# The final RMSNorm at the end of a fused encoder block: last squares, factor and output scaling rearranged over the engines

## What was changed

- For the second half, the ones-matmul sums the squares of blocks 13, 14 and 15 one by one (`ONES_LAST`), and GpSimd adds only blocks 1 to 12; the first half is as before.
- Squares go round six buffers (the two of tE, tS and tD each) instead of the two of tE.
- The second half's factor is written by two Exp from the same logarithm: one into bank 0, which VectorE reads, one into SF, which GpSimd reads; the copy is gone there.
- ScalarE multiplies the second half's blocks for GpSimd (2, 5, 8, 11, 14) by the gain right after their squares, and block 15 of the first half ahead of the second half's factor.

```diff
+        SQB = [tE[0], tE[1], tS[0], tS[1], tD[0], tD[1]]
+        ONES_LAST = (1, 3)
+        def sqb(h, b):
+            return SQB[((NB - 1) * h + b - 1) % 6]
...
+        LAST_FACTOR = 0
...
         def final_sum(pe, h):
-            pe.wait_ge(GD.h, GD.at("sqf", h, NB - 2))
+            k = ONES_LAST[h]
+            pe.wait_ge(GD.h, GD.at("sqf", h, NB - 1 - k))
             ones_sum(pe, bank(6 + h), SF[:, h, :], True, False)
-            pe.wait_ge(AD.h, AD.at("sqf", h, NB - 1))
-            ones_sum(pe, bank(6 + h), tE[TE["sqf", h, NB - 1]], False, True).then_inc(
-                MM.h, MM.up("sqf", h, NB - 1))
+            for b in range(NB - k, NB):
+                pe.wait_ge(AD.h, AD.at("sqf", h, b))
+                ones_sum(pe, bank(6 + h), sqb(h, b), False, b == NB - 1).then_inc(MM.h, MM.up("sqf", h, b))
...
         def final_vector(v, h, b):
-            v.wait_ge(AD.h, AD.at("SF", h))
+            v.wait_ge(AD.h, AD.at("rf" if h else "SF", h))
-            v.scalar_tensor_tensor(out=x, in0=x, scalar=PW(GF + b), in1=bank(6 + h), op0=ALU.mult,
+            v.scalar_tensor_tensor(out=x, in0=x, scalar=PW(GF + b), in1=bank(LAST_FACTOR if h else 6), op0=ALU.mult,
                                    op1=ALU.mult).then_inc(VD.h, VD.up("out", h, b))
...
         def last_square(a, h, b):
             a.wait_ge(VD.h, VD.at("dl", h, b))
...
-            te_free(a, "sqf", h, b)
-            a.activation(out=tE[TE["sqf", h, b]], in_=x1v[:, h, b, :], func=AF.Square).then_inc(
-                AD.h, AD.up("sqf", h, b))
+                i = (NB - 1) * h + b - 1 - 6
+                if i >= 0:
+                    was = divmod(i, NB - 1)
+                    was = (was[0], was[1] + 1)
+                    if was[1] >= NB - ONES_LAST[was[0]]:
+                        a.wait_ge(MM.h, MM.at("sqf", *was))
+                    else:
+                        a.wait_ge(GD.h, GD.at("sqf", *was))
+                a.activation(out=sqb(h, b), in_=x, func=AF.Square).then_inc(AD.h, AD.up("sqf", h, b))
+            if h == 1 and b in FINAL_GPSIMD[1]:
+                a.wait_ge(AD.h, AD.at("sqf", h, b))
+                final_gain(a, h, b)

         def final_factor(a, h):
             B = bank(6 + h)
             a.wait_ge(MM.h, MM.at("sqf", h, NB - 1))
             a.activation(out=B, in_=B, func=AF.Ln, scale=1.0 / D, bias=EPS).then_inc(AD.h, AD.up("lnf", h))
             a.wait_ge(AD.h, AD.at("lnf", h))
...
+            if h == 0:
+                a.activation(out=B, in_=B, func=AF.Exp, scale=-0.5).then_inc(AD.h, AD.up("rf", h))
+                a.wait_ge(AD.h, AD.at("rf", h))
+                a.copy(out=SF[:, h, :], in_=B).then_inc(AD.h, AD.up("SF", h))
+            else:
+                a.wait_ge(VD.h, VD.at("dl", 1, NB - 1))
+                a.activation(out=bank(LAST_FACTOR), in_=B, func=AF.Exp, scale=-0.5).then_inc(AD.h, AD.up("rf", h))
+                a.activation(out=SF[:, h, :], in_=B, func=AF.Exp, scale=-0.5).then_inc(AD.h, AD.up("SF", h))
...
                 if b >= 2:
                     final_gain(a, 0, b - 2)
+            final_gain(a, 0, NB - 2)
+            final_gain(a, 0, NB - 1)
             final_factor(a, 1)
-            final_gain(a, 0, NB - 1)
-            for b in range(NB):
-                final_gain(a, 1, b)
...
         def add_last_square(g, h, b):
-            if 0 < b < NB - 1:
+            if 0 < b < NB - ONES_LAST[h]:
```

More of the change, by code:

```diff
@@ L408, in build @@
         ring += [("sc2", h, b) for h in (1, 0) for b in range(3, NB, 4)]
-        ring += [("sqf", h, b) for h in range(2) for b in range(1, NB)]
         TE = {k: i % 2 for i, k in enumerate(ring)}
         TE_BEFORE = {k: ring[i - 2] if i > 1 else None for i, k in enumerate(ring)}
+        SQB = [tE[0], tE[1], tS[0], tS[1], tD[0], tD[1]]
+        ONES_LAST = (1, 3)
+        def sqb(h, b):
+            return SQB[((NB - 1) * h + b - 1) % 6]
         def te_free(act, *key):
@@ L417, in te_free @@
                 return
-            if was[0] == "cv" or was == ("sqf", 0, NB - 1):
-                sig = VD if was[0] == "cv" else MM
-            elif was in (("sq2", 1, NB - 1),):
+            if was[0] == "cv":
+                sig = VD
+            elif was == ("sq2", 1, NB - 1):
                 sig = MM
@@ L423, in te_free @@
                 sig = GD
-            name = {"sc1": "sc1", "cv": "cv_ew", "sq2": "sq2", "sc2": "sc2", "sqf": "sqf"}[was[0]]
+            name = {"sc1": "sc1", "cv": "cv_ew", "sq2": "sq2", "sc2": "sc2"}[was[0]]
             act.wait_ge(sig.h, sig.at(name, *was[1:]))
@@ L1536, in last_square @@
             a.wait_ge(VD.h, VD.at("dl", h, b))
+            x = x1v[:, h, b, :]
             if b == 0:
-                a.activation(out=SF[:, h, :], in_=x1v[:, h, b, :], func=AF.Square).then_inc(AD.h, AD.up("sqf", h, b))
-                return
-            te_free(a, "sqf", h, b)
-            a.activation(out=tE[TE["sqf", h, b]], in_=x1v[:, h, b, :], func=AF.Square).then_inc(
-                AD.h, AD.up("sqf", h, b))
+                a.activation(out=SF[:, h, :], in_=x, func=AF.Square).then_inc(AD.h, AD.up("sqf", h, b))
+            else:
[11 more added lines that the diff above has]
+                final_gain(a, h, b)
         def final_factor(a, h):
@@ L1548, in final_factor @@
             a.wait_ge(AD.h, AD.at("lnf", h))
-            a.activation(out=B, in_=B, func=AF.Exp, scale=-0.5).then_inc(AD.h, AD.up("rf", h))
-            a.wait_ge(AD.h, AD.at("rf", h))
-            a.copy(out=SF[:, h, :], in_=B).then_inc(AD.h, AD.up("SF", h))
+            if h == 0:
+                a.activation(out=B, in_=B, func=AF.Exp, scale=-0.5).then_inc(AD.h, AD.up("rf", h))
+                a.wait_ge(AD.h, AD.at("rf", h))
+                a.copy(out=SF[:, h, :], in_=B).then_inc(AD.h, AD.up("SF", h))
+            else:
+                a.wait_ge(VD.h, VD.at("dl", 1, NB - 1))
+                a.activation(out=bank(LAST_FACTOR), in_=B, func=AF.Exp, scale=-0.5).then_inc(AD.h, AD.up("rf", h))
+                a.activation(out=SF[:, h, :], in_=B, func=AF.Exp, scale=-0.5).then_inc(AD.h, AD.up("SF", h))
         def final_gain(a, h, b):
@@ L1686, in add_last_square @@
                     g.wait_ge(GD.h, GD.at("sqf", h, b - 1))
-                g.tensor_tensor(out=SF[:, h, :], in0=SF[:, h, :], in1=tE[TE["sqf", h, b]], op=ALU.add).then_inc(
+                g.tensor_tensor(out=SF[:, h, :], in0=SF[:, h, :], in1=sqb(h, b), op=ALU.add).then_inc(
                     GD.h, GD.up("sqf", h, b))
```

## The computation

```python
def rmsnorm(x, g):
    xf = x.astype(jnp.float32)
    y = xf * lax.rsqrt(jnp.mean(xf * xf, axis=-1, keepdims=True) + EPS)
    return (y * g.astype(jnp.float32)).astype(x.dtype)

    # one layer: D_MODEL 2048, D_FF 5632, 4 x 2048 tokens, float32
    h = rmsnorm(x, norm1_g[l])
    ...   # input projection, gated convolution, pooling mixer, gated merge
    x = x + merged @ w_o[l]
    h2 = rmsnorm(x, norm2_g[l])
    x = x + swiglu(h2, w_ffn_gate[l], w_ffn_up[l], w_ffn_down[l])
return rmsnorm(x, final_g)
```

## Where the time went without the edit

| | before |
|---|---|
| median of 3 runs | 1493.7 us |
| profiled execution, own time | 1492.66 us |
| its span, slowest core | 1491.1 us |
| spans of the 8 cores | 1486.4 to 1491.1 us |
| PE busy | 1433.1 us (96%) |
| DVE busy | 1074.8 us (72%) |
| ACT busy | 288.3 us (19%) |
| POOL busy | 275.8 us (18%) |
| DMA, mean over the span | 96 GB/s |
| last row of the timeline, end of the store issues | 1486.5 us |

### One profiled run, no edit

One profiled execution on the slowest core, in us unless ns is written; L12 is line 12 of the kernel. 1 busy time (PEld: TensorE's weight loads), 2 busy tenths in 40 slices (PEclk: granted clock), 3 DMA queues, 4 the chain that ended last, 5 costly groups with the idle time before them and its releaser, 6 DMA issues.

```text
span 1491.1 us, 22073 instructions; the slowest of 8 cores (1486.4 to 1491.1 us)
## 1 busy us (share of the span) xinstructions
PE 1433.1 (96%) x6862; PEld 643.8 (43%) x6862; DVE 1074.8 (72%) x1674; ACT 288.3 (19%) x474; POOL 275.8 (18%) x287
## 2 busy tenths in 40 slices
PE   8999999999999999999999999999999999999994
PEld 3444444344444444444444344434443444344441
DVE  4877788766677768476767976697669866976454
ACT  3611101222111223330011011101110111011143
POOL 0200000000000046520000420042003200320065
PEclk9999999999999999999999999999999999999997
DMA  9944356556655596534444444444544455445525
GB/s 233 169 67 75 57 78 98 78 75 85 92 83 77 79 254 127 93 57 85 85 85 85 86 85 85 85 85 81 90 85 79 80 90 91 74 80 90 89 59 205
DMA packets 26175, 143.18 MB, mean 96 GB/s; under 512 B 3024, under 2 KB 3280, under 8 KB 11472
## 3 DMA queue, kind: packets, MB, share of 16 engines
q0 software_dynamic: 17568, 116.40, 48.2%
q1 hardware_dynamic: 8496, 25.37, 5.1%
HBM read 249.77 MB, written 8.39 MB: 173 GB/s over the span
## 4 chain that ended last, share of the span: by engine, by line
PE 87%; DVE 5%; issue 4%; ACT 2%; DMA 1%; POOL 0%; DVEq 0%; POOLq 0%; SPq 0%; ACTq 0%
PE ps L475 85%; PE ps L497 1%; DMA arena<-x_t 1%; DVE arena L979 1%; DVE arena L923 1%; DVE arena L867 1%; DVE arena L1061 1%; DVE arena L1131 1%; ACT arena L1392 0%; ACT arena L1576 0%; DVE arena L818 0%; POOL arena L1708 0%; DVE arena L886 0%; DVE arena L1067 0%; ACT arena L1556 0%
## 5 line engine op out<-in xcount | busy, mean ns | idle before, releaser
L475 PE MATMUL ps<-arena 128*128 128x512 bf16 x6384 | 1393.0, 380 | 28.9 <-DVE arena L1061 11.2
L475 PEld LDWEIGHTS ps<-arena 128*128 128x128 bf16 x6384 | 620.0, 98 | 799.5 <-issue 69.7
L867 DVE TENSOR_TENSOR arena<-arena 128x1024 bf16<-128x1024 bf16 x450 | 318.6, 734 | 6.6 <-DMA arena<-wpack 3.9
L1649 POOL DMA_DIRECT2D arena<-wpack x105 | 56.9, 542 | 809.1 <-PE ps L475 789.2
L979 DVE TENSOR_TENSOR arena<-ps,arena 128x512 f32<-128x512 f32 x192 | 128.0, 684 | 45.3 <-PE ps L475 28.6
L1086 DVE TENSOR_TENSOR arena<-arena,ps 128x512 f32<-128x512 f32 x106 | 72.6, 685 | 83.8 <-PE ps L475 83.6
L1460 ACT COPY arena<-ps 128x512 f32<-128x512 f32 x106 | 61.7, 582 | 360.3 <-PE ps L475 354.6
L1061 DVE TENSOR_TENSOR arena<-ps,arena 128x512 f32<-128x512 f32 x106 | 72.7, 686 | 41.7 <-PE ps L475 36.2
L1067 DVE TENSOR_TENSOR arena<-ps,arena 128x512 f32<-128x512 f32 x106 | 72.9, 687 | 19.1 <-PE ps L475 17.2
L1009 DVE TENSOR_TENSOR arena<-ps,arena 128x512 f32<-128x512 f32 x63 | 43.5, 690 | 48.4 <-PE ps L475 48.4
L1698 POOL TENSOR_TENSOR arena<-arena 128x512 f32<-128x512 f32 x40 | 56.6, 1415 | 86.9 <-DVE arena L1061 68.7
(11 more groups left out here) (101 smaller groups left out, 590.3 us busy)
## 6 DMA issues: line engine op xcount, KB each, us to landing
arena<-wpack POOLq DMA_DIRECT2D x106, 1024.0 KB, 9.7
arena<-x_t SPq DMA_DIRECT2D x8, 1024.0 KB, 15.2
arena<-x_t SPq DMA_DIRECT2D x16, 512.0 KB, 14.5
out<-arena SPq DMA_DIRECT2D x32, 256.0 KB, 2.8
arena<-wpack POOLq DMA_DIRECT2D x16, 320.0 KB, 5.2
arena<-x_t SPq DMA_DIRECT2D x1, 128.0 KB, 2.6
prm<-sparams SPq DMA_DIRECT2D x1, 64.0 KB, 2.6
pos_sb<-pos SPq DMA_DIRECT2D x1, 8.0 KB, 11.8
```

The lines of the kernel that those rows point to most:

```text
L475: ins = pe.matmul(out, lhs(k), rhs(k), start=(k == first), stop=(k == last), skip_group_check=True)
L867: v.tensor_tensor(out=weight(n, name), in0=q[a], in1=q[c], op=op).then_inc(VD.h, VD.up("w", n, i))
L1649: g.dma_start(out=ba(RAW[wslot(n)], sz), in_=wpack[:, off:off + sz]).then_inc(LW[wslot(n)].h, LW[wslot(n)].up(n))
```

## Forecast, written ahead of the run

TensorE was taken to bound the kernel until its last down-projection matmul, then the stores; a first store about 3.6 us earlier and one block fewer (0.74 us) sum to 4.3 us, giving 1489.4 us, between 1487.3 and 1492.0.

## Timing with the edit

Run time stayed within half a per cent, down by 0.28%.

The changed kernel takes 1489.63 us against 1493.48 us (medians), 3.85 us less. The ratio of the executions is 0.9972 with a 95% interval of 0.9962 to 0.9982, which is 2.7 to 5.7 us; one execution of eight on each side ran slow (1735 and 1757 us) and is left out of it. The profiled execution took 1488.8 us, and its spans go from 1484.0 to 1487.3 us over the cores (before: 1486.4 to 1491.1).

What follows compares the result with a forecast made beforehand.

Steps and rivals of the forecast that it cites:

- from there the stores bind: Behind the last down-projection matmul: from the second half's first store, 17 blocks of 262 KB leave at about 354 GB/s.
- The sum that followed: At the stores: first second-half store issued about 3.6 us earlier, one block fewer (0.74 us); together 4.3 us, 0.3%.
- The forecast had 1.6 us: Behind the last matmul: four ones-sums of about 0.95 us follow at once and end at 1470.0, 1.6 us earlier.
- mere insurance: Second half's scaling: VectorE and GpSimd deliver 16 blocks in some 7.5 us, DMA needs 11.8, so prescaled blocks are only insurance.
- the forecast counted 0.7 us for it: Behind the ones-sums: VectorE starts after two ScalarE steps instead of three, another 0.7 us; first block ready about 1472.2.
- The block that leaves the stream of stores: Store stream: the first half's block 15 is scaled and stored earlier, so one block fewer, 0.74 us, stands in it.
- The rival: First half's sum: extra squares buffers and gains crowd ScalarE or GpSimd, TensorE waits; about 1495 us, no separate chance given.
- the last stores held up at the end: Kernel's end, part of the 1495 us case: the eight cores' last stores are held by memory, not their start.

## Afterwards

### Why the predicted time was right and its account of the end was not

The forecast was 1489.4 us, a gain of 4.3 us, reasoned from the stores: they were said to bind behind the last matmul, and the change to start their stream sooner and to take one block out of it. The measured median is 1489.63, 3.85 us less than before. The interval of the gain is 3 us wide, so that the forecast hit within 0.2 us is luck; that it lies near has a reason in part, as it counted one of two paths that end nearly together.

"Tail" is the time from a core's own last down-projection matmul to the end of its span, as a median of the eight cores. A ones-sum is a matmul with a matrix of ones, which sums one block of squares over the partitions. "The factor" is what ScalarE makes of that sum and by which all blocks are scaled.

**The main cause.** What set the size of the gain is GpSimd's path: it finishes its last scaled block 3.61 us sooner behind the last matmul (15.33 before, 11.72 after), while the stores, nearly tied with it before, gained more. In the changed kernel the span ends with the DRAIN, the closing instruction of GpSimd's queue. It ends 9.1 us after GpSimd's last scaled block, 0.86 us later than the last store's landing. In the kernel before, the two ends nearly coincided (24.38 and 24.13 us behind a core's last matmul), and now they are 20.81 and 19.95. The tail of the eight cores fell by 3.64 us, from 24.64 to 21.00. With four idle GpSimd multiplies added behind everything, which no store waits for, the tail grew by 4.73 us while the stores ended where they did. With two of GpSimd's blocks moved to VectorE it fell by 1.06 us, down to the end of the stores.

**The step that failed** is "from there the stores bind": the forecast took the end of the stores as the end of the kernel and had no term for GpSimd's close. The sum that followed was right about the stores: they were to end 4.3 us sooner and did so by 4.18 us. But 0.5 us of that is not in the tail, because GpSimd's path, which was not counted, gained only 3.6. The time came out right since both paths were tied before and the change shortens both by nearly the same; nothing in the forecast saw to that.

**What the 3.61 us consist of**, all on GpSimd's path:

- The sum over the partitions ends 1.70 us sooner (5.13 to 3.43 us behind the last matmul). With one square instead of three given to TensorE the tail was 1.80 us longer. On the three cores whose clock stayed at its upper level (granted 1.00 of 2.4 GHz) until the sum was done, it ended at 4.71 to 4.74 us before, so 1.3 us of this is the idle gap less two more ones-sums, and the other 0.4 us at the median is the lower clock, which came with the gap on the other five. The forecast had 1.6 us by two misses against each other. It halved the 1.88 us of two ones-sums to 0.95 us each, but the records overlap: they start 0.43 us apart and last 0.59, so four sums in a row take 3.60 us and not 3.8, of which 0.16 overlap the last matmul. And it read the sum before on the slowest core, where it ended at 5.46 us, late by the clock.
- GpSimd's first block starts 2.11 us behind the sum instead of 2.79. With the five gains put back behind the factor alone it was 2.66 and the tail 0.57 us longer. So the gain applied by ScalarE ahead of the factor gives 0.55 us of this; the other 0.13 us remain for the second exponential in the copy's place, which does not wait for the first (0.49 us from start to start, where the copy came 0.67 us behind the exponential). The forecast called these prescaled blocks mere insurance; that is wrong for the same reason, as it looked at the stores only.
- One block fewer behind the factor, 1.23 us (7.41 to 6.18 us of work). With the gain of the first half's block 15 put back behind the factor the tail was 1.85 us longer, which is this block and the 0.55 us of a gain once more. The gain's 0.55 us is shared by these two edits: whichever stays behind the factor brings it back, so the single edits add up to more than the whole.

**What brings nothing here.** The exponential written straight into a bank lets VectorE start 0.5 us sooner, and the forecast counted 0.7 us for it. With VectorE made to wait for the second exponential, the first store went 0.5 us later and the tail stayed at 21.02 us. It is gain in hand for when GpSimd's path gets shorter. The block that leaves the stream of stores likewise shortens only the stores' end; that follows from the ends measured and was not tried by itself.

**The rival** named in the forecast, extra work on ScalarE or GpSimd holding TensorE in the first half's sum, did not come about: the twelve records of the changed kernel's ones-sums, the first half's among them, have no idle time ahead of them, and all cores' tails agree within 0.09 us. Nor were the last stores held up at the end, as it also said: they were through 4.18 us sooner. Whether the six square buffers matter was not tried by itself.

### What to carry to other kernels

An engine's last instruction is not its end: look at the closing instruction of each queue, and ask which one ends last before saying that the last stores do. Here GpSimd should have stopped at least 9 us before the last store lands. With two blocks fewer on it the tail fell by 1.06 us more, though the times are too scattered to show it. When stores and a queue's close are tied, shorten both, and give VectorE the last blocks once GpSimd's close is the later one. Where cores finish their main work several microseconds apart, counting from each core's own last matmul shows differences of 0.1 us that the time of the slowest core hides.

### What the runs showed of the hardware

- Each engine's queue closes with one DRAIN, on line 278 of the kernel. GpSimd's ended 9.04 to 9.10 us (medians) after GpSimd's last 128x512 multiply in all eight kernels profiled, whether stores were still running (with three blocks on GpSimd) or had long ended (with four more multiplies: stores through at 20.07 us behind the last matmul, DRAIN done at 25.55). VectorE's and ScalarE's ended within 0.1 us of their last instruction: in the kernel before VectorE's began at 1474.8 us and took 6.30 us, to 1481.1, where its last block ended too. The tensor work here was 128x512 multiplies each time; whether other GpSimd work is followed by the same 9 us no run shows, nor what GpSimd does in them. The Trainium skill, page "VectorE: DVE Perf Modes", section "The DRAIN you can't avoid", describes a boilerplate DRAIN of about 12 ns on all engines, from the code around the kernel. SyncE's 7 ns is of that order; the others' closing DRAINs are not (GpSimd's 10 to 16 us, of which 9.1 follow its last work), so they are not the kind that the page means, or its figure does not hold for them. Which of the two, no run shows.
- TensorE's clock: with 2.75 us of idleness ahead of the ones-sums the granted clock read 1.00 of 2.4 GHz from 1468 to 1470 us and 0.50 from 1470 to 1472 (core 3 of the kernel before), and the end of the four records came 4.71 to 5.64 us behind the last matmul, by core. The scatter is the clock's: on cores 0, 2 and 6, where 1.00 was granted to the end, the four records took 1.95 to 1.96 us, on the others 2.37 to 2.89. The shortest and the longest sum of the kernel before, first core 0 and then core 1:

```profile
1465.52 1.95 PE L497 MATMUL ps<-arena,ones 128*128 128x512 f32 x4 [2.76 <-POOL arena L1687]
1466.00:1468.00 2.00, 1.47 (x4) 0.38 (x2) 0.00 (x0) 0.43 (x1) 0.00 (x0) 1.00 0.93 346
```

```profile
1466.25 2.89 PE L497 MATMUL ps<-arena,ones 128*128 128x512 f32 x4 [2.75 <-POOL arena L1687]
1466.00:1468.00 2.00, 1.75 (x3) 0.82 (x4) 0.00 (x0) 0.00 (x0) 0.11 (x1) 0.78 1.03 379
1468.00:1470.00 2.00, 1.14 (x2) 0.00 (x0) 0.00 (x0) 0.67 (x2) 0.00 (x0) 0.50 0.28 103
```

  With no gap, eight records end after 3.43 to 3.44 us on every core, with 1.00 granted until 1472 on core 7. They take 3.60 us, more than the four, but twice the matmul work was done sooner behind the last matmul, and without the scatter.
